# Row-tiled score pairs, two banks of sums and background matmuls one by one in an attention and Fourier block

## The edit

Background matmuls stand in the list one by one (transposes by fours, key-value matmuls and the gate matmuls of the Fourier half by twos), each placed by its cost between the groups, where before four or eight stood together. Some steps on VectorE are separate entries now (`sa`, `qq`, `eg`), and gates are copied from PSUM to SBUF first (`gb`), where ScalarE's tanh (`tg`) and the product read them. The sums alternate between two banks by pair of heads, and the background has two banks. The score matmul of a unit is two matmuls of 64 rows and 256 columns, one per key head, on partitions 0 to 63 and 64 to 127, into different banks; the query tile has no zeros any more and is half as large. The gates of the first chunk move ahead of the attention.

```diff
-BG = list(range(ACC + 1, 8))
+BG = list(range(ACC + 2, 8))
...
+PARTS = {"tr": 2, "kv": 4, "u": 8, "q": 8, "ga": 8, "gf": 8, "out": 8}
+COST = {"tr": 225, "kv": 218, "u": 216, "y1": 216, "kt": 110, "q": 216, "qt": 220, "ga": 216, "gf": 218,
+        "fx": 432, "fo": 436, "yt": 220, "out": 216}
+
+
+def parts(*x):
+    return [x + (n,) for n in range(PARTS[x[0]])]
+
+
+def last_part(x):
+    return x[-1] == PARTS[x[0]] - 1
...
+        it += parts("kv", T)
+        if T + 3 < hi:
+            it.append(("sa", T + 3))
+        it += parts("u", T)[:4]
         if T + 3 < hi:
             it.append(("st", T + 3))
+        it += parts("u", T)[4:]
...
-    qT = [get((4, 512), BF16) for _ in range(2)]
+    qT = [get((4, 256), BF16) for _ in range(2)]
...
-    th = get((512,), F32)
+    gb = [get((512,), F32) for _ in range(2)]
+    th = [get((512,), F32) for _ in range(2)]
...
-    def acc(t, ab):
-        return bank(ACC)[:, (t * 2 + ab) * 65:(t * 2 + ab + 1) * 65]
+    def acc(H, t, ab):
+        return bank(ACC + H % 2)[:, (t * 2 + ab) * 65:(t * 2 + ab + 1) * 65]
+
+    def piece(i, u, ab, sz):
+
+        return S_BASE[i % 2] + (ab * sz + u) // 2, (u % 2) * 256
...
-                ins = e.matmul(bank(S_BASE[i % 2] + n), kT[jb][:, kt * 128:(kt + 1) * 128], qT[C % 2][:, hp, :], start=True, stop=True)
+                for ab in range(2):
+                    b, o = piece(i, n, ab, len(g))
+                    ins = e.matmul(bank(b)[:, o:o + 256], kT[jb][64 * ab:64 * ab + 64, kt * 128:(kt + 1) * 128],
+                                   qT[C % 2][64 * ab:64 * ab + 64, hp, :], start=True, stop=True)
...
+                H = 4 * C + hp
                 if kt == 0:
-                    H = 4 * C + hp
-                    if H:
-                        e.wait_ge(S["y"], H)
+                    if H >= 2:
+                        e.wait_ge(S["y"], H - 1)
...
-                        o = n * 512 + ab * 256 + t * 128
-                        ins = e.matmul(acc(t, ab), pT[i % 3][:, o:o + 128], vx[jb][:, kt, ab, :],
+                        b, o = piece(i, n, ab, len(g))
+                        o += (b - S_BASE[i % 2]) * 512 + t * 128
+                        ins = e.matmul(acc(H, t, ab), pT[i % 3][:, o:o + 128], vx[jb][:, kt, ab, :],
...
-                for kc in range(4 * part, 4 * part + 4):
-                    ins = e.matmul(ps, hT[T % 3][:, kc, :], wu[:, kc, :], start=(kc == 0), stop=(kc == 7))
-                if part == 1:
+                T, kc = x[1:]
+                ins = e.matmul(use(x), hT[T % 3][:, kc, :], wu[:, kc, :], start=(kc == 0), stop=(kc == 7))
+                if last_part(x):
                     ins.then_inc(S["um"], 1)
...
+            elif k in ("ga", "gf") and last_part(x):
+                n = GATE[x[:-1]]
...
+                e.tensor_copy(gb[n % 2], bank(BANK[x[:-1]])).then_inc(S["gc"], 1)
```

More of the change, by code:

```diff
@@ L201, in window @@
             late.append(x)
-            if i > 12 and k < 28 and x[0] not in ("u", "q", "ga", "gf", "out"):
+            if i > 24 and k < 28 and (x[0] not in PARTS or last_part(x)):
                 late.append(("wc", k))
@@ L223, in frac @@
         tot = float(sum(cost(x) for x in xs)) or 1.0
-        c, out = 0.0, []
+        c, out, within = 0.0, [], False
         for x in xs:
-            second = x[0] in ("u", "q", "ga", "gf", "out") and x[-1] == 1
-            out.append((out[-1][0] if second else c / tot, x))
+            out.append((out[-1][0] if within else c / tot, x))
+            if x[0] in PARTS:
+                within = not last_part(x)
             c += cost(x)
@@ L237, in make_plan @@
     first, its, last = pass1(0, NP)
-    plan += first[:3] + [("wc", k) for k in range(8)] + first[3:]
+    plan += first[:5] + [("wc", k) for k in range(8)] + first[5:]
     for T, it in enumerate(its):
@@ L247, in make_plan @@
         if T == 26:
-            plan += [("q", 0, 0), ("q", 0, 1)]
+            plan += parts("q", 0)
         if T == 27:
-            plan += [("q", 1, 0), ("q", 1, 1), ("qn", 0)]
+            plan += [("qq", 0)] + parts("q", 1)
         if T == 28:
-            plan += [("qn", 1)]
+            plan += [("qn", 0), ("qq", 1)]
+        if T == 28:
+            plan += parts("ga", 0) + [("tg", "ga", 0)]
+        if T == 29:
+            plan += [("qn", 1), ("eg", "ga", 0)] + parts("ga", 1) + [("tg", "ga", 1)]
         if T == 30:
+            plan += [("eg", "ga", 1)]
+        if T == 31:
             plan += [("qt", 0), ("qt", 1)]
@@ L259, in make_plan @@
     sides = [[] for _ in range(NC_P)]
-    c, w = 0.0, 0
+    c, w, within = 0.0, 0, False
     for x in side:
-        if not (x[0] == "u" and x[2] == 1):
+        if not within:
             w = min(NC_P - 1, int(c / total * (NC_P - 0.2)))
+        if x[0] in PARTS:
+            within = not last_part(x)
         sides[w].append(x)
@@ L295, in place_loads @@
             first["w", x[1]] = last["w", x[1]] = n
-        elif x[0] == "out" and x[2] == 0 and x[3] == 0:
+        elif x[:1] == ("out",) and x[2:] == (0, 0):
             first["r", x[1]] = n
@@ L342 @@
     _key = None
-    if _x[0] in ("tr", "kv", "y1", "kt", "qt", "yt", "fx", "fo"):
+    if _x[0] in ("y1", "kt", "qt", "yt", "fx", "fo"):
         _key = _x
[L345 to L348, removed]
+    elif _x[0] in PARTS and _x[-1] == 0:
+        _key = _x[:-1]
     if _key is not None:
@@ L357 @@
 for _x in PLAN:
[L358 to L363, removed]
+    if _x[0] in ("ga", "gf") and last_part(_x):
+        GATE[_x[:-1]] = len(GATE)
 def freed(use):
@@ L517, in pe, with free, use @@
     def pe(e):
-        def free(use):
-            b = BEFORE[use]
+        def free(key):
+            b = BEFORE[key]
             if b is not None:
                 e.wait_ge(S[freed(b)[0]], freed(b)[1])
-            return bank(BANK[use])
+            return bank(BANK[key])
+        def use(x):
+            return free(x[:-1]) if x[-1] == 0 else bank(BANK[x[:-1]])
         def scores(i):
@@ L577, in pe @@
             elif k == "tr":
[L578 to L581, removed]
+                T, part = x[1:]
+                if part == 0:
+                    e.wait_ge(S["h"], T + 1)
+                ps = use(x).bitcast(BF16)
+                for kc in range(4 * part, 4 * part + 4):
                     ins = e.transpose(ps[:, kc * 128:(kc + 1) * 128], hb[T % 2][:, kc * 128:(kc + 1) * 128], ident)
-                ins.then_inc(S["trm"], 1)
+                if last_part(x):
+                    ins.then_inc(S["trm"], 1)
             elif k == "kv":
[L585 to L589, removed]
+                T, part = x[1:]
+                if part == 0:
+                    e.wait_ge(S["hT"], T + 1)
+                    e.wait_ge(S["wc"], 8)
+                ps = use(x)
+                for kc in (2 * part, 2 * part + 1):
                     ins = e.matmul(ps[:, 0:256], hT[T % 3][:, kc, :], wkv[:, kc, :], start=(kc == 0), stop=(kc == 7))
-                ins.then_inc(S["kvm"], 1)
+                if last_part(x):
+                    ins.then_inc(S["kvm"], 1)
             elif k == "u":
-                T, part = x[1:]
-                ps = free(x[:2]) if part == 0 else bank(BANK[x[:2]])
-                for kc in range(4 * part, 4 * part + 4):
-                    ins = e.matmul(ps, hT[T % 3][:, kc, :], wu[:, kc, :], start=(kc == 0), stop=(kc == 7))
-                if part == 1:
+                T, kc = x[1:]
+                ins = e.matmul(use(x), hT[T % 3][:, kc, :], wu[:, kc, :], start=(kc == 0), stop=(kc == 7))
+                if last_part(x):
                     ins.then_inc(S["um"], 1)
@@ L614, in pe @@
             elif k == "q":
-                A, part = x[1:]
+                A, kc = x[1:]
                 C, t = A // 2, A % 2
-                ps = free(x[:2]) if part == 0 else bank(BANK[x[:2]])
-                if part == 0:
+                if kc == 0:
                     e.wait_ge(S["hl", 0], 16 * (C + 1))
                     e.wait_ge(S["wc"], 16)
-                for kc in range(4 * part, 4 * part + 4):
-                    ins = e.matmul(ps, hTc[:, t, kc, :], wqa[:, kc, 0:512], start=(kc == 0), stop=(kc == 7))
-                if part == 1:
+                ins = e.matmul(use(x), hTc[:, t, kc, :], wqa[:, kc, 0:512], start=(kc == 0), stop=(kc == 7))
+                if last_part(x):
                     ins.then_inc(S["qm"], 1)
@@ L632, in pe @@
             elif k == "ga":
-                A, part = x[1:]
-                ps = free(x[:2]) if part == 0 else bank(BANK[x[:2]])
-                if part == 0:
+                A, kc = x[1:]
+                if kc == 0:
                     e.wait_ge(S["hl", 0], 16 * (A // 2 + 1))
-                for kc in range(4 * part, 4 * part + 4):
-                    ins = e.matmul(ps, hTc[:, A % 2, kc, :], wqa[:, kc, 512:1024], start=(kc == 0), stop=(kc == 7))
-                if part == 1:
+                ins = e.matmul(use(x), hTc[:, A % 2, kc, :], wqa[:, kc, 512:1024], start=(kc == 0), stop=(kc == 7))
```

(115 more changed lines are left out.)

75 lines of the change are left out of this document (35 added, 40 removed).

## What the kernel has to compute

```python
def _mixer_layer(x, ln_w, w_in, q_norm, k_norm, w_f, b_f, w_out):
    h = _rmsnorm(x, ln_w)
    proj = jnp.einsum("bsd,de->bse", h, w_in)              # 1024 -> 2304
    q, k, v, g_a, u_f, g_f = jnp.split(proj, SPLITS, axis=-1)   # 512 128 128 512 512 512
    q = _apply_rope(_rmsnorm(q by head, q_norm), cos, sin)      # 8 heads of 64
    k = _apply_rope(_rmsnorm(k by head, k_norm), cos, sin)      # 2 heads of 64
    y_attn = _block_attention(q, k, v) * jax.nn.silu(g_a)       # softmax over all keys
    y_four = _fourier_mix(u_f, w_f, b_f) * jax.nn.silu(g_f)     # fft2, then 4 group matrices
    y = jnp.concatenate([y_attn, y_four], axis=-1)
    return x + jnp.einsum("bse,ed->bsd", y, w_out)
# then a final rmsnorm; on x_prompt (8, 4096, 1024) and x_sample (2, 8192, 1024)
```

## The kernel as it stood

| | before |
|---|---|
| time, median of 3 runs | 3066.97 us (3065.35 to 3067.54) |
| time of the profiled execution | 3067.18 us |
| span of its slowest core | 3065.6 us (eight cores: 3052.2 to 3065.6) |
| granted TensorE clock, slowest core | 0.957 of full speed |
| TensorE busy | 2480.3 us, 81% |
| ScalarE busy | 2138.9 us, 70% |
| VectorE busy | 1165.4 us, 38% |
| GpSimd busy | 641.4 us, 21% |

### Profiler output for the unedited kernel

One profiled execution on the slowest core, in us unless ns is written; L12 is line 12 of the kernel. 1 busy time (PEld: TensorE's weight loads), 2 busy tenths in 40 slices (PEclk: granted clock), 3 DMA queues, 4 the chain that ended last, 5 costly groups with the idle time before them and its releaser, 6 DMA issues.

```text
span 3065.6 us, 74856 instructions; the slowest of 8 cores (3052.2 to 3065.6 us)
## 1 busy us (share of the span) xinstructions
PE 2480.3 (81%) x26064; PEld 1486.7 (48%) x26064; DVE 1165.4 (38%) x2872; ACT 2138.9 (70%) x2337; POOL 641.4 (21%) x1067
## 2 busy tenths in 40 slices
PE   4867877787887788788878887878888888888887
PEld 3434444444454455445444554545454554545454
DVE  3555445544554464455445532212121212121202
ACT  3546655566566566666666666889888888888886
POOL 4642122222321222222222221101010101010100
PEclk8989999999999999999999999999999999999999
DMA  6843222111211111111211110000000000010100
GB/s 206 262 140 96 64 63 70 52 53 52 66 52 46 59 60 60 53 52 53 66 53 52 53 52 31 16 30 15 30 15 30 22 23 33 13 37 9 36 2 29
DMA packets 83348, 168.91 MB, mean 55 GB/s; under 512 B 17584, under 2 KB 37808, under 8 KB 82992
## 3 DMA queue, kind: packets, MB, share of 16 engines
q1 hardware_dynamic: 82992, 164.12, 16.8%
HBM read 120.05 MB, written 44.04 MB: 54 GB/s over the span
## 4 chain that ended last, share of the span: by engine, by line
PE 57%; ACT 15%; DVE 11%; issue 10%; POOL 4%; DMA 1%; DVEq 1%; ACTq 0%; SPq 0%; POOLq 0%
PE psum L538 24%; ACT arena L707 15%; PE psum L558 12%; PE psum L690 5%; PE psum L596 4%; PE psum L649 3%; PE psum L622 2%; DVE arena L776 2%; PE psum L638 2%; PE psum L590 1%; PE psum L659 1%; DVE arena L812 1%; DVE arena L813 1%; DVE arena L831 1%; DVE arena L882 1%
## 5 line engine op out<-in xcount | busy, mean ns | idle before, releaser
L707 ACT ACTIVATE arena<-psum 128x1024 bf16<-128x1024 f32 x2048 | 2008.9, 1023 | 560.9 <-PE psum L558 362.8
L538 PE MATMUL psum<-arena 128*128 128x512 bf16 x4096 | 1258.3, 389 | 301.3 <-ACT arena L707 273.8
L558 PEld LDWEIGHTS psum<-arena 128*128 128x128 bf16 x16384 | 801.8, 99 | 658.3 <-issue 222.1
L558 PE MATMUL psum<-arena 128*128 128x65 bf16 x16384 | 870.3, 196 | 122.3 <-DVE arena L776 121.6
L538 PEld LDWEIGHTS psum<-arena 128*128 128x128 bf16 x4096 | 317.0, 99 | 539.5 <-issue 414.2
L979 POOL TENSOR_TENSOR arena<-arena 128x256 f32<-128x256 f32 (+1 forms) x96 | 61.5, 640 | 861.9 <-DVE arena L892 487.1
L690 PE MATMUL psum<-arena 128*128 128x512 bf16 x768 | 202.5, 389 | 9.2 <-DVE arena L831 8.8
L1045 POOL TENSOR_SCALAR arena<-arena 128x1 f32<-128x1 f32 x48 | 9.2, 191 | 916.8 <-DVE arena L960 916.8
L596 PE MATMUL psum<-arena 128*128 128x512 bf16 x768 | 198.7, 389 | 1.0 <-DVE arena L831 1.0
L948 DVE TENSOR_TENSOR arena<-psum,arena 128x512 f32<-128x512 f32 x96 | 66.3, 690 | 310.6 <-PE psum L690 310.6
L917 DVE SCALAR_TENSOR_TENSOR arena<-arena,psum 128x512 bf16<-128x512 f32 x48 | 33.0, 688 | 234.6 <-ACT arena L750 234.6
(11 more groups left out here) (87 smaller groups left out, 2244.6 us busy)
## 6 DMA issues: line engine op xcount, KB each, us to landing
arena<-xs SPq DMA_DIRECT2D x80, 512.0 KB, 3.5
arena<-xp SPq DMA_DIRECT2D x64, 512.0 KB, 4.3
yp<-arena SPq DMA_DIRECT2D x32, 512.0 KB, 2.7
hts<-arena SPq DMA_DIRECT2D x48, 256.0 KB, 4.5
arena<-hts SPq DMA_DIRECT2D x24, 512.0 KB, 3.5
arena<-w_in SPq DMA_DIRECT2D x32, 256.0 KB, 4.6
yo<-arena SPq DMA_DIRECT2D x16, 512.0 KB, 2.7
arena<-mt SPq DMA_DIRECT2D x24, 256.0 KB, 3.3
```

Of the source, the lines that this page charges most:

```text
L538: ins = e.matmul(bank(S_BASE[i % 2] + n), kT[jb][:, kt * 128:(kt + 1) * 128], qT[C % 2][:, hp, :], start=True, stop=True)
L558: ins = e.matmul(acc(t, ab), pT[i % 3][:, o:o + 128], vx[jb][:, kt, ab, :], start=(kt == 0 and t == 0 and ab == 0), stop=(kt == nkt(C) - 1 ...
L707: e.activation(pT[i % 3][:, 0:512 * len(g)], bank(S_BASE[i % 2], len(g)), AF.Exp, scale=0.125).then_inc(S["ex"], 1)
```

## Measured

Change in run time: -12.2%.

The changed kernel takes 0.8777 of the time before, with a 95% interval of 0.8756 to 0.8799: about 2691 us against 3066, or 375 us less. In some executions the cores of one die ran at a lower clock and took up to 2879 us; the ratio leaves these out, and the profile is read on core 2, whose die was undisturbed (2690.2 us).

What follows compares the result with a forecast made beforehand. TensorE was taken to limit the middle stage and ScalarE's exponentials to bound the last. First stage 250, middle 1370 (1108 busy, half of 297 idle, some 110 for shape changes), last 1060: together 2680 us, range 2570 to 2900.

Steps and rivals of the forecast that it cites:

- the end of the middle stage: Prompt's attention with background, after a first stage of 250 us: forecast to take 1370 us, with TensorE the limit.
- half of TensorE's idle time in the middle stage: Prompt's attention: half of TensorE's 297 us of idle time was counted in the stage's 1370 us.
- The pairs: Score matmuls in both attention stages: row-tiled halves running at once halve 0.43 us per group, 215 us less each stage.
- The price of the changes of shape: TensorE, middle stage: tile shape changes twice per group, some 110 us added.
- The forecast's worse case: TensorE's array empties at each change of shape, at 0.16 us, eating the pairs' gain: about 2930 us.
- The second bank of sums: Value matmuls on TensorE: removes most of the 121.6 us in which they wait for VectorE.
- The single background matmuls: Background on TensorE: holds up the next scores less, which is part of ScalarE's 560.9 us of idling.
- VectorE's added copies: More copies on VectorE, listed against the gains, with no size of their own.
- The last stage: Sample's attention with projections: TensorE falls to 776 us, so ScalarE bounds it, 1011 plus 50, 1060 us.

## Looking back

### Why the time came out as forecast, and for other reasons

**The main cause.** The largest single part of the 375 us, 170 us, is that ScalarE no longer stands in its list at gates that TensorE has not made yet. Gates are now copied out of PSUM by VectorE, and the tanh on ScalarE and the product on VectorE stand further down the list. With only that undone the kernel took 2861 us against 2691. ScalarE then waited 220 us for gate matmuls, instead of 64 for the copies, and TensorE 234 us, instead of 98, for exponentials to free a score buffer. The kernel before had 233 and 274 us of these waits, while finished scores lay behind the tanh. VectorE still stands at the gates: 392 us at the products before, 370 at the copies now. The copy and the later place were undone together, so which of them is needed is not shown; and up to some 40 of the 170 us, an estimate from the spread of the cores, go with a lower granted clock on the slowest ones.

**The other parts, each undone alone.** With one bank of sums for two (and the third background bank back) the kernel took 74 us more, with the rotary steps late in the list 48 more, with scores of 128 rows 48 more, and with background in lumps of four 16 less. The sum is 170 + 74 + 48 + 48 - 16 = 324 us. The other 51 are the rest of the reordering and what the parts do to one another; no run tells them apart.

**The forecast of 2680 us** was right in its direction, and in its number partly by luck. It put the end of the middle stage at 1620 us and the length of the last at 1060; they were 1683 and 1007. So the middle stage ended 63 us later than forecast and the last was 53 shorter, and the two misses nearly cancel. The forecast took half of TensorE's idle time in the middle stage, about 149 us, to go. It fell by 142 us, from 308 to 165, but largely through the gates, which the forecast did not name: with them alone undone it was 272.

**The pairs**, its largest term at 215 us less of TensorE in each stage, were wrong. TensorE's busy time fell by 38 us in the middle stage and 70 in the last. The halves do run at once, but the two changes of shape per group (the scores that one exponential takes) give the time back: 0.32 us for scores where overlap alone would give 0.215, and 0.09 to 0.10 before the next scores. A group needs 0.67 us of TensorE besides its background, instead of 0.69. Put into the kernel before by themselves, the pairs gave a ratio of 1.0026, with the middle stage at a granted clock of 0.89 instead of 0.95. The Trainium skill, TensorEngine Tiling (Array Packing), Key Properties, says that tiles work independently and that changing the tiling mode drains TensorE. The trace agrees with the first, since the halves start together; for the second it shows 0.10 us a change. The forecast also took 0.42 us, the length of eight value matmuls to their last result, for the time in which they are issued. By the distance of the starts that is 0.26; no term of its sum used it.

**The price of the changes of shape** was put at 110 us in the middle stage, 0.05 each. It is about 0.10 each, 200 us. The forecast's worse case, 0.16 each and 2930 us, lay on the other side of it, and left the gates' gain out as the likeliest case did.

**The second bank of sums** was to remove most of the 121.6 us in which value matmuls waited for VectorE. It removed all of that wait, and putting one bank back brought 102 us of it back and cost 74 us. The term was right in kind.

**The single background matmuls** were to shorten ScalarE's idling. They do so in the last stage (1007 us against 1055 with lumps), but the middle stage is 63 us longer for them (1480 against 1417). Why is open.

**VectorE's added copies** were counted as a cost. With the later place of the tanh they are the largest gain: a copy of 0.69 us takes the gate out of the bank, and ScalarE need not stand at it. The profile before had the sign of it, 233 us of ScalarE's idling at two lines of tanh, but the forecast read only the exponential's idle time, and put part of that on the lumps.

**The last stage** was forecast at 1060 us, on ScalarE's 1011 busy us as a floor, and took 1007, with 966 busy. The floor was not one. The rows of the forecast show exponentials at 0.96 us each where their scores came just in time. In the changed kernel they follow each other every 0.929 us and overlap, and in the kernel before two whose scores lay ready started 0.92 us apart. This is 33 of the pairs' 48 us: without pairs the last stage took 1044 us, at 0.961 us an exponential. That the shorter way from a free score buffer to new scores (0.39 us to the pairs' last result, 0.59 to the full matmuls') is what lets the next exponential start early fits these rows, and was not tried by itself. The Trainium skill, ScalarE: Activation LUTs, What ACT_TABLE_LOAD costs, says that back-to-back ACTIVATEs overlap by about 93 ns. The trace agrees where scores are ready: an exponential alone lasts 1.02 us, and the pace is 0.93.

### What to carry to other kernels

In a list that all engines walk in order, look for an engine whose next entry reads what another engine has yet to compute, while its main work already lies ready. A copy by a third engine and a place further down the list cut such waits of ScalarE from 233 us to 64 here, and were together worth 170 us. A tile shape that halves a matmul must be priced with the changes of shape around it, and a busy time is a floor only if its instructions already run as close together as they can. A total that comes out as forecast does not show that its terms did; compare them stage by stage.

### What the runs showed of the hardware

- A change between matmuls of 128 and 64 rows cost TensorE about 0.10 us each way at full clock: 0.32 us from scores to value matmuls where 0.215 would do, 0.74 from three 512-column background matmuls to scores where 0.65 would do, and 0.36 from eight 65-column value matmuls to scores where 0.26 would do.
- Exponentials of 128x1024 from PSUM, 1.02 us alone, followed each other every 0.92 to 0.93 us where their scores were ready, and every 0.96 where these came just in time.
- A shorter instruction stream can come with a lower granted clock. With pairs alone the middle stage had 0.89 instead of 0.95 and was 52 us longer, though the last was 34 shorter. In the changed kernel with its background in lumps of four, TensorE stood idle from 1000.8 to 1002.5 us, ran on at full clock for 0.4 us, and was then granted about the lower of its two levels (1.2 and 2.4 GHz) for 3.3 us. The clock was below full before the idle stretch too (0.69, with TensorE busy throughout), so these rows do not show what lowers it (windows of that kernel: stretch in us, length, busy time of PE, PEld, DVE, ACT and POOL, clock, DMA share, GB/s):

```profile
998.00:1000.70 2.70, 2.70 (x24) 1.06 (x21) 0.67 (x2) 0.00 (x0) 0.62 (x2) 0.69 0.00 0
1000.80:1002.50 1.70, 0.00 (x0) 0.00 (x0) 1.70 (x3) 1.63 (x3) 0.00 (x0) 1.00 0.00 0
...
1002.90:1006.20 3.30, 3.23 (x38) 1.70 (x36) 0.54 (x1) 3.20 (x4) 0.00 (x0) 0.52 0.41 164
```
